# Moving the stick-breaking product from VectorE to GpSimd and dealing out the weight splits anew

## The chip, the cores and the metric

The kernel runs on the 8 cores of one Trainium2 chip, in one launch. Its time is the device time of the slowest core, in microseconds. A core has TensorE (PE, with its weight loads as PEld), VectorE (DVE), ScalarE (ACT), GpSimd (POOL) and SyncE (SP), whose queue issues all the loads and stores here. Each engine works through its own list of instructions in order, and they meet through semaphores.

## The reference

One layer of an encoder step for 1024 prompt frames and 32 sample frames of width 1024. The input projection feeds two branches; both are projected, gated and added, then comes a SwiGLU FFN, with an RMS norm ahead of and behind each half. The branch that the change touches is the stick-breaking one:

```python
def sb_attend(q, k, v, q_pos0):
    z = einsum('bqhd,bkhd->bhqk', q, k) * SCALE
    log_fail = where(vis, log_sigmoid(-z), 0.0)
    log_w = z + cumsum(log_fail, axis=3, reverse=True)
    w = exp(where(vis, log_w, NEG))
    return einsum('bhqk,bkhd->bqhd', w, v)
```

In the kernel the keys lie in reverse order, so that a weight is sigmoid(z) times the running product of sigmoid(-z) over the keys ahead of it.

## The kernel before

Each core owns 128 prompt frames and 4 sample frames. It computes keys and values for all frames, and queries, gates, branch, output projection and FFN for its own 132. Matrix products are made exact enough by splitting: a weight tile (`w_raw`, 128x1024 f32, 112 of them behind the first ones, loaded by SP in the order of use) becomes a high half in f16, made by ACT (`split_hi`, line 567), and the rest, a low half in f16, made by DVE (`split_lo`, line 1337). Three products of halves then make one.

PE starts with products of a tile of ones (`keep_busy`, line 876), which nobody reads, until the first activations are there. Then come the keys, the values and the last units of the projections, beside the attention. That middle part is written as a loop of slots, n = 0 to 15, over the list `ITEMS`: slots 0 to 3 are softmax attention of four pairs of heads, slot 4 the same for the sample, slots 5 to 8 and 10 to 13 stick-breaking attention of four pairs of heads (called the B slots), in two steps each: slots 5, 7, 10 and 12 take the near 512 keys, slots 6, 8, 11 and 13 the far 512, which go on from the last value of the near ones (`carried`). Slot 9 is the sample. Slots 14 and 15 only finish.

In slot n each engine has a fixed order:

- PE: scores of item n (`scores`, line 1155 for B); the first units of `BESIDE[n]` (pieces of the projections: V, K, Q, and the gates G); the transposes of item n-1 (`turn`, line 1176); the other units; the product of the turned weights of item n-1 with the values (`weigh`, line 1221). In slots 12 to 14 halves of the branch projection (lines 1094 and 1098) stand among them.
- ACT: the output of item n-2 (line 776); two sigmoids of item n, of z into `wgt` and of -z into `fail` (lines 746 and 747); the evictions of the first units; where `SPLITS[n]` is over 1, one `split_hi`; the copy of the turned weights of item n-1 out of PSUM (`turned_out`, line 768); the evictions of the other units; the rest of the `SPLITS[n]` high halves.
- DVE: the low half of the output of item n-2 (line 1533); for item n the scans of two heads (line 1520), in near slots a copy of the last column (line 1524), and the product of `wgt` with the scanned `fail` (line 1526), which releases the transposes of slot n+1; then the low halves, as many as ACT made high ones, and odd jobs: differences of keys (lines 1399 and 1544), of queries (line 1453), `own_scale` (lines 1600 to 1604) in slot 5, and `xog` (line 1593) in slots 12 and 13.
- POOL: in the softmax slots the product of weights and 1/sum (line 1723), two small copies of queries (lines 1734 and 1741), and nothing after that.

A scan is `dve.tensor_tensor_scan(f, f, f, ...)`, with both inputs the same tile in SBUF. A load of a tile waits for the low half of the tile that had its place.

After the slots come the branch projection, the sums with the gates, the output projection (line 1279), a norm, and the FFN, in which DVE's low halves run without a gap.

Of the kernel before, what the change touches and what calls it, by code (L numbers as in the profile page):

```python
# [8 lines left out]
ALU = mybir.AluOpType  # L9
# [85 lines left out]
EARLY = {12: ([], [0]), 13: ([], [1]), 14: ([2, 3], [4])}  # L95
UNITS = BEFORE + [u for parts in BESIDE for part in parts for u in part]
OWN_UNITS = [u for u in UNITS if u[0] in "QG"]
SPLITS = [1, 1, 1, 1, 2, 1, 2, 2, 2, 2, 2, 1, 2, 1, 2]
FIRST_SPLITS = 11


# [65 lines left out]
def build(nc, x_list, x_own, w_stream, gains, consts, sinks, rel_bias, onehot, cache_ka, cache_va, cache_kb,  # L167
# [3 lines left out]
    with ExitStack() as outer:  # L171
# [386 lines left out]
        def _(act):  # L558
# [220 lines left out]
            for n in range(N_ITEMS + 2):  # L779
                if n >= 2:  # L780
                    item_out(n - 2)
                if n < N_ITEMS:
                    item(n)
                first, second, *third = BESIDE[n] if n < len(BESIDE) else ([], [])
                for unit in first:
                    unit_out(*unit)
                splits = SPLITS[n] if n < len(SPLITS) else 0
                if splits > 1:
                    split_hi(w_next)
                    w_next = next_split(w_next)  # L790
                    splits -= 1
                if 1 <= n < 3:
                    for c in range(3):
                        k_first(n - 1, c)
                if 1 <= n <= N_ITEMS:
                    turned_out(n - 1)
                if ("Q", 7) in first:
                    q_first(qb_hi[:, 2:4, :], range(6, 8), 2)
                for unit in sum(third, second):
                    unit_out(*unit)  # L800
                for _ in range(splits):
                    split_hi(w_next)
                    w_next = next_split(w_next)
# [70 lines left out]
        @block.tensor  # L874
        def _(pe):

            def keep_busy(to, count):


                pe.wait_ge(ones_ready, 1)  # L880
                for _ in range(count):
                    pe.matmul(to[:, 0:OWN], ones[:, 0:P], ones[:, :], start=True, stop=True)  # L882

            def early_first(p, k):

# [21 lines left out]
                for p in range(2):  # L907
                    early_rest(p, k)

            keep_busy(bank[3][:, 0, :], 22)  # L910
            for p in range(2):
                for k in range(2):
                    early_first(p, k)
# [366 lines left out]
                last.then_inc(used, 1)  # L1280
            pe.wait_ge(summed, KT)
            added_sum(0)
            keep_busy(turn_bank[:, 0, :], 10)

            firsts = [(f, n) for f in range(2) for n in range(2)]
            for f, n in firsts:
# [46 lines left out]
        def _(dve):  # L1333
# [171 lines left out]
            def stick(n):  # L1505

                kind, t = ITEMS[n]
                m = sticks(n)
                dve.wait_ge(z_read, z_reads(n))
                if kind == "Bs":  # L1510
                    f, w = fail_s[:, :], wgt_s[:, :]
                    dve.tensor_tensor_scan(f[:, 1:], f[:, 1:], f[:, 1:], 1.0, ALU.mult, ALU.min).then_inc(scanned, 1)
                    dve.wait_ge(scanned, m)
                    dve.tensor_tensor(w, w, f[:, 0:BKEYS], ALU.mult).then_inc(w_ready, 1)
                    return
                at_, far = 513 * (t % 2), t % 2
                need(dve, carried, far * (t // 2 + 1))
                for head in range(2):
                    f = fail[:, head, 1 + at_:513 + at_]
                    done = dve.tensor_tensor_scan(f, f, f, fail[:, head, 513:514] if far else 1.0, ALU.mult, ALU.min)  # L1520
                done.then_inc(scanned, 1)
                dve.wait_ge(scanned, m)
                if not far:
                    dve.tensor_copy(fail[:, :, 513:514], fail[:, :, 512:513]).then_inc(carried, 1)
                w = wgt[:, n % 2, :].rearrange("p (a k) -> p a k", a=2)
                dve.tensor_tensor(w, w, fail[:, :, at_:at_ + 512], ALU.mult).then_inc(w_ready, 1)

            def out_rest(n):

# [181 lines left out]
        def _(pool):  # L1711
# [27 lines left out]
            for a in range(2):  # L1739
                rows = slice(a * HD, (a + 1) * HD)  # L1740
                pool.tensor_copy(qz_b[rows, :, DQ * a:DQ * (a + 1)], q32[rows, 4:8, P:]).then_inc(qz_ready, 1)
                pool.wait_ge(qz_ready, a + 3)


def bucket(rel):

# [118 lines left out]
```

## Time and profile before

| | us |
|---|---|
| three runs | 323.79, 324.3, 326.74; median 324.3 |
| the profiled execution's own time | 324.42 |
| its span on the slowest core (core 5) | 322.3 |
| spans of the eight cores | 320.4 to 322.3 |
| busy in the span: PE, DVE, ACT, POOL | 307.6, 261.7, 214.3, 9.1 |

A row of the timeline gives the start in microseconds from the start of the span, how long it took, the engine and line, the operation, what is written from what, and how many such instructions are merged (x). In brackets stands how long the engine sat idle before it and what released it. A DVE instruction's record overlaps the next one's by some 0.08 us when both are ready.

### The profile page before, as it was taken

How to read it: one execution, taken by the hardware profiler on the slowest of the kernel's cores; microseconds unless marked ns; L12 is line 12 of the kernel's file. 1: busy time of each engine (PE TensorE's matmuls, PEld its weight loads, DVE VectorE, ACT ScalarE, POOL GpSimd, SP SyncE). 2: the span in 40 equal slices, each digit the busy share in tenths (PEclk: the TensorE clock that was granted, in tenths of full speed). 3: DMA queues.
4: the chain of work that ended last, by engine and by line, in shares of the span. 5: the costliest groups of instructions: out<-in, count | busy, mean ns of one | idle time of the engine just before them, and what ended most of it. 6: DMA issues, size and time to landing. Idle time of an engine off the chain costs nothing.

```text
span 322.3 us, 8804 instructions; the slowest of 8 cores (320.4 to 322.3 us)
## 1 busy us (share of the span) xinstructions
PE 307.6 (95%) x3765; PEld 279.8 (87%) x3765; DVE 261.7 (81%) x373; ACT 214.3 (66%) x349; POOL 9.1 (3%) x17
## 2 busy tenths in 40 slices
PE   8999999999999999999999899999999999999991
PEld 8998878789886776888898789998999999999991
DVE  1798999876665755799987798889699999989954
ACT  3898745295644553889756879532888888789911
POOL 0000000001101110200000000000000000000000
PEclk9999999999999999999999999999999999999997
DMA  6995358795720225794999679699999999999201
GB/s 170 303 329 182 123 199 82 87 281 161 232 62 8 67 65 181 240 278 147 289 318 343 219 208 298 231 282 320 315 316 298 342 333 338 328 313 324 84 2 67
DMA packets 22014, 70.61 MB, mean 219 GB/s; under 512 B 2776, under 2 KB 5400, under 8 KB 21976
## 3 DMA queue, kind: packets, MB, share of 16 engines
q1 hardware_dynamic: 21976, 70.05, 71.2%
q8 instruction: 30, 0.49, 0.6%
q14 instruction: 8, 0.07, 0.1%
HBM read 68.26 MB, written 1.79 MB: 217 GB/s over the span
## 4 chain that ended last, share of the span: by engine, by line
PE 67%; DVE 21%; ACT 8%; issue 4%; ACTq 0%; DVEq 0%
DVE w L1337 11%; PE bank L1004 10%; PE bank L983 7%; PE bank L1068 7%; PE bank L1059 7%; PE bank L1007 5%; PE bank L891 5%; PE bank L1279 4%; PE bank L882 3%; PE bank L898 2%; PE bank L1221 2%; PE bank L1155 2%; ACT w L567 2%; PE bank L1094 2%; DVE fail L1520 1%
## 5 line engine op out<-in xcount | busy, mean ns | idle before, releaser
L1337 DVE SCALAR_TENSOR_TENSOR w<-w_raw,w 128x1024 f16<-128x1024 f32 x100 | 118.7, 1217 | 6.6 <-ACT w L567 6.6
L567 ACT ACTIVATE w<-w_raw 128x1024 f16<-128x1024 f32 x100 | 101.4, 1053 | 1.6 <-DMA w_raw<-in_w_stream 1.2
L1004 PE MATMUL bank<-xn,w 128*128 128x132 f16 x960 | 65.0, 220 | 0.0
L1004 PEld LDWEIGHTS bank<-xn,w 128*128 128x128 f16 x960 | 57.5, 97 | 1.7 <-issue 1.1
L1007 PE MATMUL bank<-xn,w 128*128 128x132 f16 x480 | 37.7, 220 | 0.0
L1007 PEld LDWEIGHTS bank<-xn,w 128*128 128x128 f16 x480 | 30.2, 97 | 0.0
L983 PE MATMUL bank<-w,x 128*128 128x256 f16 x192 | 22.7, 273 | 1.6 <-issue 1.0
L1004 PE MATMUL bank<-act,w 128*128 128x132 f16 x352 | 23.8, 220 | 0.0
L1068 PE MATMUL bank<-x,w 128*128 128x384 f16 (+1 forms) x144 | 22.5, 313 | 0.0
L1520 DVE TENSOR_TENSOR_SCAN fail<-fail 128x512 f32<-128x512 f32 x16 | 19.1, 1238 | 4.0 <-ACT fail L747 4.0
L983 PEld LDWEIGHTS bank<-w,x 128*128 128x128 f16 x192 | 18.0, 98 | 5.0 <-issue 1.2
L1059 PE MATMUL bank<-w,x 128*128 128x256 f16 x192 | 21.8, 273 | 0.0
L1004 PEld LDWEIGHTS bank<-act,w 128*128 128x128 f16 x352 | 21.2, 97 | 0.1
L1059 PEld LDWEIGHTS bank<-w,x 128*128 128x128 f16 x192 | 18.5, 98 | 2.7 <-issue 0.2
L1068 PEld LDWEIGHTS bank<-x,w 128*128 128x128 f16 x144 | 14.0, 98 | 7.0 <-issue 0.2
L635 ACT ACTIVATE x<-x_raw,gain_lift 128x1056 f16<-128x1056 f32 x8 | 9.4, 1178 | 9.4 <-DVE x L1411 9.3
L1353 DVE SCALAR_TENSOR_TENSOR x_lo<-x_raw,gain,x_hi 128x1056 fp32r<-128x1056 f32 x8 | 10.5, 1312 | 5.8 <-ACT x_hi L579 5.8
L1279 PE MATMUL bank<-m,w_raw 128*128 128x132 f32 x128 | 14.6, 276 | 0.0
L1279 PEld LDWEIGHTS bank<-m,w_raw 128*128 128x128 f32 x128 | 14.5, 190 | 0.0
L1007 PE MATMUL bank<-act,w 128*128 128x132 f16 x176 | 13.9, 220 | 0.5 <-DVE w L1337 0.5
L814 ACT ACTIVATE sq<-bank 128x132 f32<-128x132 f32 x16 | 4.5, 283 | 14.6 <-PE bank L1279 7.3
L768 ACT ACTIVATE wt<-bank 128x512 f32<-128x512 f32 x20 | 11.1, 600 | 2.2 <-PE bank L1176 2.2
(229 smaller groups left out, 509.0 us busy)
## 6 DMA issues: line engine op xcount, KB each, us to landing
w_raw<-in_w_stream SPq DMA_DIRECT2D x114, 512.0 KB, 8.6
x_raw<-in_x_list SPq DMA_DIRECT2D x8, 528.0 KB, 10.1
bias<-rel_scratch SPq DMA_DIRECT2D x1, 1024.0 KB, 19.6
out_kb<-k_near SPq DMA_DIRECT2D x1, 576.0 KB, 4.1
own<-in_x_own SPq DMA_DIRECT2D x1, 528.0 KB, 5.0
w_raw<-in_w_stream SPq DMA_DIRECT2D x4, 128.0 KB, 7.7
w_raw<-in_w_stream SPq DMA_DIRECT2D x2, 256.0 KB, 9.6
ckb<-in_cache_kb SPq DMA_DIRECT2D x1, 512.0 KB, 5.7
```

The source lines that it names most:

```text
L567: act.activation(w16[:, w_place(i), 0, :, :], w_raw[raw_place(i)][:, :, :], ACT.Copy, scale=W_LIFT).then_inc(w_hi_done, 1)
L768: act.activation(wt[:, n % 2, 4 * j:4 * j + 4, :], turn_bank[:, j, :].rearrange("p (m q) -> p m q", m=4), ACT.Copy).then_inc(wt_out, 1)
L891: pe.matmul(k_bank(p, c)[:, 0:width], w[:, p, k, :], x_hi[:, k, at_:at_ + width], start=(k == 0 and m == 0), stop=False)
L983: last = pe.matmul(v_bank(t)[0:r, :].rearrange("r (n d) -> r n d", n=2), x16[:, k, xm, OFF[t]:OFF[t] + r], w16[:, T_V:T_V + 2, wm, k, :], ...
L1004: pe.matmul(acc_of(s), w16[:, place, 0, s, :], x[:, m, k_of(s), :], start=first_of(s) and m == 0, stop=False)
L1007: last = pe.matmul(acc_of(s), w16[:, place, 1, s, :], x[:, 0, k_of(s), :], start=False, stop=last_of(s) and not wait_rest)
L1059: last = pe.matmul(to[0:r, 0:2 * P].rearrange("r (n d) -> r n d", n=2), x16[:, k, xm, OFF[n]:OFF[n] + r], w16[:, w_place(T_V_MORE):w_place ...
L1068: last = pe.matmul(to[:, 0:width], w16[:, w_place(i), wm, k, :], x16[:, k, xm, at_:at_ + width], start=(k == 0 and m == 0), stop=(k == KT ...
L1279: last = pe.matmul(acc(e), w_raw[place][:, k, :], m32[:, k, :], start=(k == 0), stop=(k == KT - 1))
L1337: dve.scalar_tensor_tensor(w16[:, w_place(i), 1, :, :], w_raw[raw_place(i)][:, :, :], W_LIFT, w16[:, w_place(i), 0, :, :], ALU.mult, ALU.s ...
L1353: dve.scalar_tensor_tensor(x_lo[:, k, :], x_raw[:, k, :], gain[:, 0, k:k + 1], x_hi[:, k, :].bitcast(F32), ALU.mult, ALU.subtract).then_in ...
L1520: done = dve.tensor_tensor_scan(f, f, f, fail[:, head, 513:514] if far else 1.0, ALU.mult, ALU.min)
```

## The change

- `SPLITS` goes from 1, 1, 1, 1, 2, 1, 2, 2 to 1, 1, 1, 2, 3, 1, 1, 1 in slots 0 to 7 and stays the same behind them: the splits of slots 6 and 7 that came first there are made in slots 3 and 4, by ACT and by DVE.
- In ACT's order the `split_hi` that stood ahead of `turned_out` stands behind it (and behind the key and query casts). In DVE's order nothing of that kind is moved, so its low half waits for the later high half.
- `keep_busy` takes a width. The opening is 6 products of 512 columns (one column of ones repeated by a step of 0) instead of 22 of 132. The second use keeps its 10 products of 132 columns. A f32 product is two instructions in the records.
- The product of `wgt` and `fail` of the B slots and of slot 9 leaves DVE for a new function `weighted` on POOL, in a loop behind all that POOL did before. It waits for the scan; in far slots for `carried` as well. On DVE the wait for its own scan is left only in near slots, ahead of the copy, which now waits for the product of the item before too, because that product reads the column.

```diff
--- before.py
+++ after.py
@@ -95,7 +95,7 @@
 EARLY = {12: ([], [0]), 13: ([], [1]), 14: ([2, 3], [4])}
 UNITS = BEFORE + [u for parts in BESIDE for part in parts for u in part]
 OWN_UNITS = [u for u in UNITS if u[0] in "QG"]
-SPLITS = [1, 1, 1, 1, 2, 1, 2, 2, 2, 2, 2, 1, 2, 1, 2]
+SPLITS = [1, 1, 1, 2, 3, 1, 1, 1, 2, 2, 2, 1, 2, 1, 2]
 FIRST_SPLITS = 11
 
 
@@ -785,10 +785,6 @@
                 for unit in first:
                     unit_out(*unit)
                 splits = SPLITS[n] if n < len(SPLITS) else 0
-                if splits > 1:
-                    split_hi(w_next)
-                    w_next = next_split(w_next)
-                    splits -= 1
                 if 1 <= n < 3:
                     for c in range(3):
                         k_first(n - 1, c)
@@ -796,6 +792,10 @@
                     turned_out(n - 1)
                 if ("Q", 7) in first:
                     q_first(qb_hi[:, 2:4, :], range(6, 8), 2)
+                if splits > 1:
+                    split_hi(w_next)
+                    w_next = next_split(w_next)
+                    splits -= 1
                 for unit in sum(third, second):
                     unit_out(*unit)
                 for _ in range(splits):
@@ -874,12 +874,14 @@
         @block.tensor
         def _(pe):
 
-            def keep_busy(to, count):
+            def keep_busy(to, count, width):
 
 
                 pe.wait_ge(ones_ready, 1)
+                one = ones[:, 0:1]
+                wide = bass.AP(tensor=one.tensor, offset=one.offset, ap=[list(one.ap[0]), [0, width]])
                 for _ in range(count):
-                    pe.matmul(to[:, 0:OWN], ones[:, 0:P], ones[:, :], start=True, stop=True)
+                    pe.matmul(to[:, 0:width], ones[:, 0:P], wide, start=True, stop=True)
 
             def early_first(p, k):
 
@@ -907,7 +909,7 @@
                 for p in range(2):
                     early_rest(p, k)
 
-            keep_busy(bank[3][:, 0, :], 22)
+            keep_busy(bank[3][:, 0, :], 6, 512)
             for p in range(2):
                 for k in range(2):
                     early_first(p, k)
@@ -1280,7 +1282,7 @@
                 last.then_inc(used, 1)
             pe.wait_ge(summed, KT)
             added_sum(0)
-            keep_busy(turn_bank[:, 0, :], 10)
+            keep_busy(turn_bank[:, 0, :], 10, OWN)
 
             firsts = [(f, n) for f in range(2) for n in range(2)]
             for f, n in firsts:
@@ -1508,10 +1510,8 @@
                 m = sticks(n)
                 dve.wait_ge(z_read, z_reads(n))
                 if kind == "Bs":
-                    f, w = fail_s[:, :], wgt_s[:, :]
+                    f = fail_s[:, :]
                     dve.tensor_tensor_scan(f[:, 1:], f[:, 1:], f[:, 1:], 1.0, ALU.mult, ALU.min).then_inc(scanned, 1)
-                    dve.wait_ge(scanned, m)
-                    dve.tensor_tensor(w, w, f[:, 0:BKEYS], ALU.mult).then_inc(w_ready, 1)
                     return
                 at_, far = 513 * (t % 2), t % 2
                 need(dve, carried, far * (t // 2 + 1))
@@ -1519,11 +1519,10 @@
                     f = fail[:, head, 1 + at_:513 + at_]
                     done = dve.tensor_tensor_scan(f, f, f, fail[:, head, 513:514] if far else 1.0, ALU.mult, ALU.min)
                 done.then_inc(scanned, 1)
-                dve.wait_ge(scanned, m)
                 if not far:
+                    dve.wait_ge(scanned, m)
+                    need(dve, w_ready, m - 1)
                     dve.tensor_copy(fail[:, :, 513:514], fail[:, :, 512:513]).then_inc(carried, 1)
-                w = wgt[:, n % 2, :].rearrange("p (a k) -> p a k", a=2)
-                dve.tensor_tensor(w, w, fail[:, :, at_:at_ + 512], ALU.mult).then_inc(w_ready, 1)
 
             def out_rest(n):
 
@@ -1741,6 +1740,22 @@
                 pool.tensor_copy(qz_b[rows, :, DQ * a:DQ * (a + 1)], q32[rows, 4:8, P:]).then_inc(qz_ready, 1)
                 pool.wait_ge(qz_ready, a + 3)
 
+            def weighted(n):
+
+                kind, t = ITEMS[n]
+                pool.wait_ge(scanned, sticks(n))
+                if kind == "Bs":
+                    pool.tensor_tensor(wgt_s[:, :], wgt_s[:, :], fail_s[:, 0:BKEYS], ALU.mult).then_inc(w_ready, 1)
+                    return
+                at_ = 513 * (t % 2)
+                if t % 2:
+                    pool.wait_ge(carried, t // 2 + 1)
+                w = wgt[:, n % 2, :].rearrange("p (a k) -> p a k", a=2)
+                pool.tensor_tensor(w, w, fail[:, :, at_:at_ + 512], ALU.mult).then_inc(w_ready, 1)
+
+            for n in range(FIRST_B, N_ITEMS):
+                weighted(n)
+
 
 def bucket(rel):
```

## Rows read from the trace of the kernel before

**Rows 1.** Page, its first line.
```profile
span 322.3 us, 8804 instructions; the slowest of 8 cores (320.4 to 322.3 us)
```

**Rows 2.** Stretch, us, busy PE PEld DVE ACT POOL (count), clock, DMA share, GB/s.
```profile
140.00:146.00 6.00, 5.52 (x79) 4.98 (x77) 5.96 (x7) 4.54 (x8) 0.00 (x0) 1.00 1.00 278
```

**Rows 3.** Waits: engine, line, what was waited for: us in all, times, longest.
```profile
PE bank L1221 <- ACT wt L768: 2.3, 4, 0.8
ACT w L567 <- DMA w_raw<-in_w_stream: 1.2, 2, 1.0
```

**Rows 4.** Products: durations in ns least/median/most, first and last start in us.
```profile
L1526 DVE TENSOR_TENSOR wgt<-wgt,fail x8: 1217/1221/1226, 136.0 to 189.5; 128x1024 f32<-128x1024 f32 x8
L1723 POOL TENSOR_TENSOR wgt<-wgt,st x4: 1106/1174/1174, 88.2 to 115.6; 128x512 f32<-128x512 f32 x4
```

**Rows 5.** DVE and GpSimd, by start: start us, us, engine, line, operation [idle before].
```profile
87.95 0.44 DVE L1394 TENSOR_TENSOR k_near<-k_near,rstd_bc 128x288 f32<-128x288 f32 x1
88.18 1.11 POOL L1723 TENSOR_TENSOR wgt<-wgt,st 128x512 f32<-128x512 f32 x1 [6.61 <-DVE st L1503]
88.31 1.40 DVE L1394 TENSOR_TENSOR ktmp<-ktmp,rstd_bc 128x384 f32<-128x384 f32 x1
89.63 0.54 DVE L1394 TENSOR_TENSOR ktmp<-ktmp,rstd_bc 128x384 f32<-128x384 f32 x1
96.34 0.17 DVE L1503 RECIPROCAL st<-st 128x2 f32<-128x2 f32 x1
96.59 1.17 POOL L1723 TENSOR_TENSOR wgt<-wgt,st 128x512 f32<-128x512 f32 x1 [7.30 <-DVE st L1503]
```

**Rows 6.** Copies of 64x16 on GpSimd: durations in ns least/median/most, starts.
```profile
L1734 POOL COPY qz_a<-q x2: 189/192/195, 81.1 to 81.4; 64x16 f32<-64x16 f32 x2
L1741 POOL COPY qz_b<-q x2: 1053/1056/1059, 133.8 to 134.9; 64x16 f32<-64x16 f32 x2
```

**Rows 7.** Slot 3, in order of time, DVE and ACT.
```profile
115.12 0.16 DVE L1501 TENSOR_TENSOR st<-st 128x2 f32<-128x2 f32 x1 [1.06 <-ACT st L730]
116.38 0.60 ACT L768 ACTIVATE wt<-bank 128x512 f32<-128x512 f32 x1
```

**Rows 8.** Slots 5 to 7, in order of time, DVE and then PE.
```profile
133.61 2.33 DVE L1520 TENSOR_TENSOR_SCAN fail<-fail 128x512 f32<-128x512 f32 x2
138.66 0.22 DVE L1600 TENSOR_SCALAR own_scale<-own_scale 128x132 f32<-128x132 f32 x1
140.16 2.45 DVE L1520 TENSOR_TENSOR_SCAN fail<-fail 128x512 f32<-128x512 f32 x2
138.14 1.04 PE L1176 MATMUL bank<-cst,wgt 128*128 128x128 f32 x8
141.05 1.09 PE L1221 MATMUL bank<-wt,v 128*64 128x128 f32 x16 [0.48 <-ACT wt L768]
144.75 1.04 PE L1176 MATMUL bank<-cst,wgt 128*128 128x128 f32 x8
```

**Rows 9.** Slots 12 to 14, in order of time, DVE and then PE.
```profile
179.81 2.34 DVE L1520 TENSOR_TENSOR_SCAN fail<-fail 128x512 f32<-128x512 f32 x2 [1.81 <-ACT fail L747]
182.14 1.09 PE L1221 MATMUL bank<-wt,v 128*64 128x128 f32 x16 [0.81 <-ACT wt L768]
190.81 1.09 PE L1176 MATMUL bank<-cst,wgt 128*128 128x128 f32 x8 [0.38 <-DVE wgt L1526]
```

**Rows 10.** Warm-up by stretches (L882 alone), and the first wait for x_lo.
```profile
1.00:4.00 3.00, 2.92 (x13) 1.00 0.56 93
8.00:9.00 1.00, 1.00 (x11) 1.00 0.71 205
11.70 0.43 PEld L898 LDWEIGHTS bank<-x_lo,w_hi 128*128 128x128 f32 x3 [0.37 <-DVE x_lo L1353]
```

**Rows 11.** The end, stretches as in rows 2.
```profile
315.00:316.00 1.00, 0.55 (x3) 0.30 (x2) 0.00 (x0) 0.68 (x3) 0.00 (x0) 1.00 0.00 0
317.00:318.00 1.00, 0.00 (x0) 0.00 (x0) 0.93 (x3) 0.00 (x0) 0.00 (x0) 0.87 0.00 0
```

## The prediction

> **What bounds the kernel now.** I first read the spans of the cores: 320.4 to 322.3 us, so core 5, which the page shows, stands for all [rows 1]. Its own time is 324.42 us, 2.1 beyond its span; the median of the runs shown is 324.3, so the sum is made against 324.4 and carries over to the median unchanged. Next a stretch of six microseconds in the B slots, where most of the change lies: PE is busy 5.5 of 6 and DVE 5.96 [rows 2]. So two engines are near their limit at once, and a wait appears wherever one falls behind the other. The waits of PE say where: 2.3 us in four waits for the copy of the turned weights [rows 3], 0.38 us in one wait for the product [rows 9]. Taking the product off DVE could at best return the 0.4; taking ACT's split out of the way could return the 2.3. Beyond the last B slot PE works on without a gap, so a delay of the slots should reach the end one for one. Transfers don't decide: ACT waited for a weight tile 1.2 us in the whole run [rows 3], and the delayed low halves only hold back loads that are that much ahead.
>
> **The product on GpSimd.** No row shows it at 128x1024. DVE needs 1.22 us for it. GpSimd takes 1.11 to 1.17 for 128x512 with two inputs [rows 4]; twice that, 2.35, is the upper end. In the row of 1.11 it started 0.1 us before DVE's previous instruction had ended, while DVE's next, the first ktmp product, took 1.40 where its twin right after took 0.54 [rows 5]. So DVE stood for 0.85 us and went on at about 89.16, just before GpSimd's end at 89.29. I read this as a shared read path that one instruction holds: 0.85 us for 512 columns, 1.70 for 1024, and a product that takes about 1.9 in all. Its lower end is 1.7. The other direction is shown too: copies of 64x16 took 0.19 us where DVE left them alone and 1.05 each beside the two scans [rows 6]. Scan, low half (L1337), k-type differences and xog all have two inputs in SBUF, so each product should block DVE 1.70 where its own cost it 1.14 (1.22 less the 0.08 by which records overlap). DVE is not relieved but loaded by some 0.55 us a slot.
>
> The Trainium skill (SBUF — State Buffer, Who interferes with whom) says the same of a DVE instruction with two SBUF inputs against a GpSimd one that reads: the second to issue blocks until the first ends. By that rule the trace agrees (1.40 against 0.54). The skill's price (GPSIMD Engine Reference, Elementwise — side-by-side cycle accounting) is 4.5 us for 2048 columns, hence as an estimate 2.25 here; with it the forecast below would be about 330.
>
> **Who gets there first.** A scan's end releases GpSimd after 0.08 us (a reciprocal that ends at 96.51 releases the product of 96.59 [rows 5]), while DVE's next ready instruction starts 0.08 before the record of the last one ends. In the slots of near keys (5, 7, 10, 12) DVE waits for its own scan and copies the carry, so GpSimd is first. In 6, 8, 11, 13 nothing holds DVE: where the high half is already there, the low half (1.14) goes ahead of the product and the product ends 1.14 later. By the times below that is so in slots 6 and 13.
>
> **Slot by slot**, as offsets to the rows:
> - Slots 3 and 4. One split more in each. In slot 3 DVE's low half now waits behind ACT's copy of the turned weights (ends 116.98) and a split, to about 118.0, and holds softmax_end(3), due at 115.12, to 119.2 [rows 7]. GpSimd's product for slot 3 then ends near 121 and is turned behind a K unit of slot 4, whose other K unit lies ahead of slot 5. PE's K units cover all of it; without that cover it would cost up to 4 us. Slot 4 now ends with two splits after the K unit instead of one, and the table load and sigmoids of slot 5 stand behind them: +0.95.
> - Slot 5. The scan starts at 134.49 rather than 133.61 (fail's sigmoid ends 0.1 before the scan now, 0.95 later then) and ends at 136.8; product 136.9 to 138.8. PE wants it at 138.14 [rows 8]: +0.8. The copy of the turned weights no longer waits for a split, so of the 0.48 wait ahead of weighing 0.45 comes back: +0.35.
> - Slot 6. DVE is blocked to 138.6, then the low part of q 0.35, low half 1.14 and the own_scale chain 1.5 (138.66 to the scan at 140.16 in the rows): the scan runs 141.7 to 144.15. High half 20 is ready by 142.7, so the low half goes first, to 145.2, product to 147.1. PE turns at 147.15 against 144.75: offset +2.4, a stall of 2.05 us.
> - Slots 6 to 8. Two more waits of the same kind, 1.0 of the 2.3 together, vanish with the split moved behind the copy: +1.4. The next products have slack: that of slot 7 ends near 151.2, wanted near 152.9; those of 8, 10 and 11 are no worse.
> - Slot 12. The wait of 0.81 at 182.14 shrinks by 0.75: +0.65.
> - Slots 12 and 13, the chain that decides [rows 9]. The scan starts at 179.81 + 1.4 = 181.2 and ends at 183.55; product holds DVE from 183.65 to 185.35; two low halves (2.28) to 187.6; xog 1.1 to 188.7; an output's low half 0.2; scan 2.4 to 191.3; low half 35, ready since 189.2, to 192.4; product 1.9 to 194.3. Turned at 194.35, was 190.81: offset +3.55, a stall of some 3 us for PE.
> - Slot 14. Both splits now follow the turned weights; DVE's last low half and with it the low half of the last output end about 0.4 later against PE than before: +3.95.
>
> **The ones.** 44 halves of 132 columns become 12 of 512: 5.8% more columns. A piece takes 0.22 us at first (13 in the 2.92 us to 4.00) and about 0.11 by 8.00 (11 touch that microsecond); 5.8% more at the faster rate ends the warm-up about 0.24 us later. But PE's weight loads then wait 0.37 us at 11.70 for x_lo [rows 10], which swallows it: 0, with ends 0 and +0.25. If that wait were gone, 0.24 would show.
>
> Sum: 324.4 + 3.95 + 0 = 328.3 us. With 1.7 for a product it is 327.9; with 2.35 (blocked 2.2) five blocked stretches on the path grow by 0.45: 330.5.
>
> **Rivals.**
> - GpSimd gets in first, always. For it: it did so at 88.3 against an instruction already queued [rows 5]. Against: there it had asked earlier. Slot 6 then costs +1.4, the deciding chain 1.14 less: 324.4 + 1.8 = 326.2.
> - No exclusion between scans or low halves and the product; the other side. Then DVE is free after the scan, slot 6's product ends at 144.4, ahead of 145.1, offsets are +0.35, then −0.62, −1.37, and +0.4 in slot 14: 323.5, within 1%. It decides as soon as a product and a low half really overlap. Rows 5 and 6 speak against it, though they show neither a low half being blocked nor a scan.
> - The clock falls in a new stall. PE was last busy at about 315.6, and the granted clock, 1.00 until then, averaged 0.87 from 317 to 318 [rows 11]; the longest idle time in the slots is 0.81 now [rows 9], and I forecast 2.05 and 3. The first pieces of ones show what half the rate means, 0.22 for 0.11 [rows 10]. A few microseconds so spent after the stall of slot 13 cost about 2: 330.3. The slowest of eight cores counts, which helps this one.
> - The reorder and the dealt out splits return more than the waits that I counted, and little of the stall appears: 321.
>
> **Chances.** Forecast 0.45, GpSimd first 0.18, no exclusion 0.12, clock 0.20, the last 0.05. The range leaves out the last, most of "no exclusion" and the far end of the long product: 324.9 to 330.8. A difference of 1% (3.2 us, about what a measurement here can tell) is passed by most of the forecast's own spread (327 to 329.5) and the clock: slower 0.58; within 0.36; faster 0.06.
>
> **What would show it.** After: low halves that take up to 2.8 us instead of 1.22 beside a GpSimd product; the product at 1.9 in slots 7 and 12 but about 3 in 6 and 13; PE's wait for wt gone and two new ones for the product of 2 and 3 us at the turns of slots 6 and 13; the 0.95 at slot 5's sigmoids; a warm-up 0.24 longer with x_lo's wait shorter by as much. Products near 1.2 with low halves at 1.22 beside them would prove me wrong, as would a PE idle time in the slots that stays near 2 to 3 us in all.

## The result and the profile after

The changed kernel takes 330.65 us (median; 329.87 to 331.07) against 324.39 for the kernel before in the same session: the ratio is 1.0178, with a 95% interval of 1.0147 to 1.021. It is slower, by 6.3 us where 3.95 were forecast. The profiled execution took 329.87 us. Executions in which one part of the chip was granted a lower clock than the rest are left out of every time and ratio, and each ratio is against the kernel before in the same session: 324.39 us here, 337.36 beside the first experiments, 325.61 beside the last ones, and 324.1 beside the four in the middle, for which two or three executions each are too few to give a ratio.

The page of the changed kernel, its first line and the line of busy times:

```profile
span 328.1 us, 8747 instructions; the slowest of 8 cores (325.6 to 328.1 us)
...
PE 309.1 (94%) x3733; PEld 276.0 (84%) x3733; DVE 263.9 (80%) x364; ACT 213.6 (65%) x349; POOL 28.6 (9%) x26
```

The product left DVE's list, yet DVE's busy time rose from 261.7 to 263.9: what stands in it is time held up. The waits say where PE lost it. Changed kernel, waits in us in all, times, longest:

```profile
PE bank L1178 <- POOL wgt L1754: 6.3, 4, 2.9
...
PE bank L1223 <- DVE o L1532: 1.1, 1, 1.1
...
ACT w L567 <- DMA w_raw<-in_w_stream: 0.9, 1, 0.9
```

The four waits for the turned weights [rows 3] are gone, 2.3 us; in their place stand four for the product and one for an output's low half. The one wait of ACT for a weight tile is 0.9 us, where two took 1.2 before, so the transfers are not where the time went.

To place the loss, I took from each trace when PE starts the marked work of a slot, in microseconds behind the scores of slot 5, as the median of the eight cores. "Turn n" is the first transpose of item n (turn 13 falls in slot 14), "out" the start of the output projection. The kernels in the lower lines are the experiments below. In most lines the cores agree within 0.1 us up to turn 13; in "product alone" and "product in halves" they don't, and the median then stands between two groups of cores.

```
                          turn 5  turn 6  scores 8  scores 13  turn 13   out
before                      9.00   15.61     19.54      54.03    61.67   72.35
changed                    10.32   18.41     21.85      55.35    66.45   78.51
ones alone                  9.00   15.61     19.54      54.03    61.67   72.36
product alone               9.44   17.53     20.97      56.93    67.35   80.00
all but the product         9.07   15.75     19.13      51.84    60.17   71.40
order alone (twice)         9.00   15.06     18.44      51.58    59.91   71.13
fills for products          9.85   15.96     19.34      52.05    60.05   71.28
DVE waits for product      10.32   17.52     20.95      54.05    64.25   76.28
product in halves          11.44   18.97     22.37      56.58    67.94   80.28
order, xog in slot 11       9.00   15.06     18.44      51.58    58.84   70.06
the same, old slot 14       9.00   15.06     18.44      51.57    58.83   69.51
```

"Out" is 6.16 us later in the changed kernel, and the two whole runs differ by 6.26. The scores of slot 5 start at 128.22 us in the changed kernel and at 128.15 before (medians; single cores lie from 127.1 to 129.1), and from "out" to the end both take 120.84. So the slots hold all of it, and nothing is given back behind them.

**The product and what it holds up.** Changed kernel, the groups of the product and of the low halves: in the first, shortest, median and longest duration in ns; in the second, busy us in all, then mean ns, then idle time ahead.

```profile
L1754 POOL TENSOR_TENSOR wgt<-wgt,fail x8: 2180/2313/3072, 136.6 to 192.1; 128x1024 f32<-128x1024 f32 x8
```
```profile
L1339 DVE SCALAR_TENSOR_TENSOR w<-w_raw,w 128x1024 f16<-128x1024 f32 x100 | 127.7, 1309 | 14.9 <-ACT w L567 14.9
```

Changed kernel, timeline of slots 5 to 8 (start, us, engine), DVE and then POOL:

```profile
136.88 3.20 DVE L1339 SCALAR_TENSOR_TENSOR w<-w_raw,w 128x1024 f16<-128x1024 f32 x1
...
143.87 1.20 DVE L1339 SCALAR_TENSOR_TENSOR w<-w_raw,w 128x1024 f16<-128x1024 f32 x1
146.04 3.25 DVE L1520 TENSOR_TENSOR_SCAN fail<-fail 128x512 f32<-128x512 f32 x2 [0.97 <-ACT fail L747]
...
155.97 4.31 DVE L1339 SCALAR_TENSOR_TENSOR w<-w_raw,w 128x1024 f16<-128x1024 f32 x2
```
```profile
136.57 2.43 POOL L1754 TENSOR_TENSOR wgt<-wgt,fail 128x1024 f32<-128x1024 f32 x1 [2.77 <-DVE fail L1520]
144.03 3.07 POOL L1754 TENSOR_TENSOR wgt<-wgt,fail 128x1024 f32<-128x1024 f32 x1 [5.03 <-DVE fail L1520]
149.37 2.19 POOL L1754 TENSOR_TENSOR wgt<-wgt,fail 128x1024 f32<-128x1024 f32 x1 [2.27 <-DVE fail L1520]
156.13 3.07 POOL L1754 TENSOR_TENSOR wgt<-wgt,fail 128x1024 f32<-128x1024 f32 x1 [4.57 <-DVE fail L1520]
```

Each way round is there. At 136.57 the product was first: the low half of 136.88 took 3.20 and ended at 140.08, about one low half (1.2) behind the product's end at 139.00. At 143.87 the low half was first: it took its 1.20, and the product took 3.07, of which 2.03 lie behind the low half's end at 145.07. While that product ran, until 147.10, the pair of scans stood too: 3.25 us where a pair takes 2.34. Nothing was faster for being side by side. Alone, the product takes 2.19.

**The stalls of PE and the clock.** Changed kernel, PE at the turns of items 5, 6 and 13, and the work behind the last; then two stretches of three microseconds with the columns of [rows 2]:

```profile
139.05 1.09 PE L1178 MATMUL bank<-cst,wgt 128*128 128x128 f32 x8 [1.15 <-POOL wgt L1754]
...
147.15 1.09 PE L1178 MATMUL bank<-cst,wgt 128*128 128x128 f32 x8 [1.66 <-POOL wgt L1754]
...
189.68 1.09 PE L1223 MATMUL bank<-wt,v 128*64 128x128 f32 x16 [1.06 <-DVE o L1532]
...
195.20 1.27 PE L1178 MATMUL bank<-cst,wgt 128*128 128x128 f32 x8 [2.91 <-POOL wgt L1754]
...
197.72 1.89 PE L1223 MATMUL bank<-wt,v 128*64 128x128 f32 x16
```
```profile
195.00:198.00 3.00, 2.80 (x24) 2.54 (x26) 1.09 (x4) 2.09 (x4) 0.14 (x1) 0.66 0.92 298
198.00:201.00 3.00, 3.00 (x41) 2.76 (x40) 2.56 (x3) 2.32 (x4) 0.00 (x0) 0.77 1.04 313
```

After the stall of 2.91 us the weighing of item 13 took 1.89 where that of item 12 took 1.09, and the granted clock, 1.00 until then, averaged 0.66 and 0.77: PE ran at 1.2 GHz for part of that time and was back at 2.4 GHz in the stretch from 201, where the mean is 1.00 again. Six of the eight cores show it: from turn 13 to "out" they take 12.06 us. On cores 5 and 6 the same stretch takes 11.23. Same program, same stall, and the difference, 0.83 us, is the price of the clock here.

### The profile page after: what moved, and what is told of

The parts are those of the page before. It is cut to its first block, busy times and chain, and to the rows that moved or that the text cites. A ratio compares the mean times of both kernels' runs of the same rounds, so it can differ in the third digit from the quotient of the medians.

```text
span 328.1 us, 8747 instructions; the slowest of 8 cores (325.6 to 328.1 us)
## 1 busy us (share of the span) xinstructions
PE 309.1 (94%) x3733; PEld 276.0 (84%) x3733; DVE 263.9 (80%) x364; ACT 213.6 (65%) x349; POOL 28.6 (9%) x26
## 4 chain that ended last, share of the span: by engine, by line
PE 59%; DVE 22%; issue 7%; ACT 6%; DMA 2%; POOL 2%; POOLq 1%; SPq 0%; ACTq 0%; DVEq 0%
DVE w L1339 12%; PE bank L1006 9%; PE bank L985 7%; PE bank L1070 7%; PE bank L1061 7%; PE bank L1009 5%; PE bank L1281 4%; PE bank L893 4%; DVE fail L1520 3%; DMA x_raw<-in_x_list 2%; PE bank L900 2%; POOL wgt L1754 2%; PE bank L1096 2%; PE bank L1178 2%; PE bank L1223 1%
## 5 line engine op out<-in xcount | busy, mean ns | idle before, releaser
L1339 DVE SCALAR_TENSOR_TENSOR w<-w_raw,w 128x1024 f16<-128x1024 f32 x100 | 127.7, 1309 | 14.9 <-ACT w L567 14.9
L1520 DVE TENSOR_TENSOR_SCAN fail<-fail 128x512 f32<-128x512 f32 x16 | 20.1, 1298 | 5.3 <-ACT fail L747 5.3
L1006 PE MATMUL bank<-act,w 128*128 128x132 f16 x352 | 23.8, 220 | 0.0
L1754 POOL TENSOR_TENSOR wgt<-wgt,fail 128x1024 f32<-128x1024 f32 x8 | 20.4, 2549 | 38.3 <-DVE fail L1520 38.3
L1178 PE MATMUL bank<-cst,wgt 128*128 128x128 f32 x80 | 11.1, 278 | 6.3 <-POOL wgt L1754 6.3
L1178 PEld LDWEIGHTS bank<-cst,wgt 128*128 128x128 f32 x80 | 8.9, 141 | 7.1 <-POOL wgt L1754 7.0
```

The lines of the kernel that those rows point to most:

```text
L1006: pe.matmul(acc_of(s), w16[:, place, 0, s, :], x[:, m, k_of(s), :], start=first_of(s) and m == 0, stop=False)
L1178: last = pe.transpose(turn_bank[:, j, m * P:(m + 1) * P], wgt[:, n % 2, at_:at_ + P], ident)
L1339: dve.scalar_tensor_tensor(w16[:, w_place(i), 1, :, :], w_raw[raw_place(i)][:, :, :], W_LIFT, w16[:, w_place(i), 0, :, :], ALU.mult, ALU.s ...
L1754: pool.tensor_tensor(w, w, fail[:, :, at_:at_ + 512], ALU.mult).then_inc(w_ready, 1)
```

## The experiments

My theory was that GpSimd's product and VectorE's operations with two operands in SBUF run one at a time, so that the product costs DVE more than it relieves it of, and that in far slots it ends behind a low half. The rivals were a cost in the order of ACT, in the split counts or in the ones; traffic of POOL's writes or just a slower product, rather than exclusion; and the clock.

**The ones alone**

```diff
-            keep_busy(bank[3][:, 0, :], 22)
+            keep_busy(bank[3][:, 0, :], 6, 512)
```

> The wide ones alone (6 products of 512 columns at the start), all else as before. If the 0.24 us that the warm-up grows is swallowed by the wait for x_lo, the time stays within 0.2 us of before (324.4). If the 0.4 us by which the changed kernel is late already at its first V product comes from the ones, the time rises by about 0.4 us. A time below before would mean that the clock rises earlier under wide products.

Measured: ratio 0.999 (0.9948 to 1.0032), and all marks of the table as before, 72.36 against 72.35. The marks count from slot 5, so they show only that nothing changes behind it. At the opening, the first product of the activations (with `x_hi`) starts at 8.44 us where it starts at 8.72 before, as medians of cores that lie from 7.6 to 9.4 and from 7.6 to 9.0. No cost of the ones can be seen; one of a few tenths would be hidden in this scatter.

**The product on GpSimd alone**, with the old order, the old splits and the old ones

```diff
-                dve.tensor_tensor(w, w, fail[:, :, at_:at_ + 512], ALU.mult).then_inc(w_ready, 1)
+            for n in range(FIRST_B, N_ITEMS):
+                weighted(n)
```

> The product on GpSimd alone, with the old order and the old dealing of splits. Exclusion (DVE stands while GpSimd reads, and the other way): DVE loses about 0.9 us a slot and had two low halves in slots 6 and 7, so the time rises more than with the whole change: +6 us or more, 330.5 to 332, with low halves of about 3.2 us beside a product. Mere slowness of GpSimd (2.2 us against 1.2, no exclusion): DVE is freed, PE's turns have 0.8 us of slack, so +0 to +1 us. Rival that the moved splits did the harm: no rise at all.

Measured: ratio 1.0257 (1.0181 to 1.0333), "out" at 80.00. Product alone, waits of PE:

```profile
PE bank L1178 <- POOL wgt L1754: 8.1, 4, 3.2
...
PE bank L1223 <- ACT wt L768: 1.3, 2, 0.8
```

The median of "out" is 7.65 us later than before, but the eight cores lie from 78.01 to 82.68, and two things are mixed in it. The clock fell on seven cores. On core 2, whose clock stayed at 1.00 in the slots, turn 13 comes at 67.34 and "out" at 78.01: the product alone costs 5.66 us there. The changed kernel takes 77.67 on its cores that kept the clock, 5.32 more than before, so the rest of the change gives only about 0.3 back. On cores 1, 3 and 6, with the same turn 13, "out" comes at 79.33 to 79.41: 1.3 to 1.4 us for the clock.

The other thing is slot 8 on cores 0, 4 and 5, where turn 8 comes 1.73 us later than on the others. Product alone, DVE and then POOL, on core 0 and then on core 1:

```profile
157.20 2.33 DVE L1339 SCALAR_TENSOR_TENSOR w<-w_raw,w 128x1024 f16<-128x1024 f32 x2
159.45 0.75 DVE L1514 TENSOR_TENSOR_SCAN fail_s<-fail_s 128x288 f32<-128x288 f32 x1
157.36 4.81 POOL L1754 TENSOR_TENSOR wgt<-wgt,fail 128x1024 f32<-128x1024 f32 x1 [4.87 <-DVE fail L1520]
```
```profile
157.91 4.31 DVE L1339 SCALAR_TENSOR_TENSOR w<-w_raw,w 128x1024 f16<-128x1024 f32 x2
158.07 3.07 POOL L1754 TENSOR_TENSOR wgt<-wgt,fail 128x1024 f32<-128x1024 f32 x1 [4.87 <-DVE fail L1520]
```

On core 1 the product gets in behind the first low half, as in the changed kernel. On core 0 it waits out both low halves and the scan of slot 9, none of them slowed, and takes 4.81 us. So an engine that waits is not always served at the end of the operation that it waits for. Among the traces here only this one shows it, in one slot on three cores.

**All but the product**

> Ones, order and splits of the change, the product left on DVE. If the product is the whole loss and the waits for the copy of the turned weights are regained (2.3 us in four, less 0.2 to 0.5 at slot 14), the time is 322.4 to 323.2. If the moved splits or the order cost anything of the 6.3 us, it is above 324.4.

This is the whole diff without the part of `weighted`. Measured: ratio 0.998 (0.9946 to 1.0013), "out" at 71.40, 0.95 ahead of before, less than the 1.2 to 2.0 us that I expected.

**ACT's order alone**, run twice

```diff
-                if splits > 1:
-                    split_hi(w_next)
...
                     turned_out(n - 1)
+                if splits > 1:
+                    split_hi(w_next)
```

> ACT's order alone: in slots with two splits the first comes behind the copy of the turned weights. All four waits of PE for that copy should go, +0.4 at slot 14: 322.3 to 322.8. Against that: DVE's low half of the same slot waits longer for its high half, and DVE is at 5.96 of 6 us; if that decides, no gain.

> The kernel before with ScalarE's order alone (turned weights out ahead of the first split's high half). In the earlier profile of this kernel the output projection's start lay 71.13 us behind the scores of slot 5 against 72.35 in the kernel before. Theory (the order alone is a gain of some 1.2 us in the slots, and all of it reaches the end): 323.2 us, ratio 0.996. Rival (what is gained in the slots is waited for again behind them, by the weights' transfers): 324.4 us, ratio 1.000. Rival (the other profile's 71.13 was one of a slower chip): 72.3 us and no gain.

Measured: "out" at 71.13 both times, 1.22 ahead; ratios 0.9969 (0.9935 to 1.0003) and 0.9942 (0.9919 to 0.9965). The first ratio alone could be 1; the second is clear of it. So the order is the good part. Against it, the new split counts (the difference to all but the product, which has the new ones as well) cost 0.27. From turn 13 to "out", however, both take 11.22 us where before takes 10.68: in slot 14 the order costs 0.54.

For the next four the marks in the traces decide.

**Fills for products.** GpSimd waits for the same scan and then fills the tile twice with a constant, so the product of weights and running fail is left out.

```diff
-                pool.tensor_tensor(w, w, fail[:, :, at_:at_ + 512], ALU.mult).then_inc(w_ready, 1)
+                pool.memset(w, 0.5).then_inc(qz_zero, 1)
+                pool.wait_ge(qz_zero, ...)
+                pool.memset(w, 0.5).then_inc(w_ready, 1)
```

> The changed kernel with the six-slot-long product of the B slots on GpSimd replaced by two fills of the same tile with a constant: it writes the same columns twice and reads nothing (the weights are then a constant; the small product of slot 9 stays). I expect some 2 us for the pair. If it is GpSimd's reading that stops DVE, the low halves beside it take 1.22 us, PE's waits at the turns of slots 6 and 13 are under 1 us, and the stretch from the scores of slot 5 to the output projection falls from 78.5 to 71 to 72.5 us. If it is writing or merely GpSimd's lateness that counts, it stays above 76 us.

Measured: "out" at 71.28; 323.04 us, against 331.08 for the changed kernel and 324.1 for the kernel before. Fills for products, the fills as a group, then three rows of DVE and two of POOL from its timeline:

```profile
L1754 POOL MEMSET wgt<- x8: 952/952/970, 136.9 to 187.1; 128x1024 f32 x8
```
```profile
142.73 1.23 DVE L1339 SCALAR_TENSOR_TENSOR w<-w_raw,w 128x1024 f16<-128x1024 f32 x1
145.77 2.34 DVE L1520 TENSOR_TENSOR_SCAN fail<-fail 128x512 f32<-128x512 f32 x2 [1.82 <-ACT fail L747]
148.15 1.00 DVE L1525 COPY fail<-fail 128x2 f32<-128x2 f32 x1
```
```profile
142.76 0.95 POOL L1754 MEMSET wgt<- 128x1024 f32 x1 [3.86 <-DVE fail L1520]
143.77 0.95 POOL L1756 MEMSET wgt<- 128x1024 f32 x1
```

GpSimd is busy 1.96 us from the scan's end, nearly the 2.19 of a product, in the same place, with twice the bytes written, and the low half beside it keeps its 1.23. From turn 6 to "out" this kernel takes 55.32 us, the changed one 60.10 (0.83 of it the clock). So neither GpSimd's latency nor its writes are the cost. What is left is that the product also reads. The copies of [rows 6], which read one tile and took 1.05 us beside scans in place of 0.19, point the same way.

**DVE waits for the product in far slots**

```diff
                 done.then_inc(scanned, 1)
+                if far:
+                    dve.wait_ge(w_ready, m)
```

> The changed kernel with one more wait: in slots 6, 8, 11 and 13 DVE starts its low halves only when GpSimd's product is done, so the product never stands behind a low half. If who gets there first costs what I said (1.14 us each in slots 6 and 13), the transposes of slot 6 start 0.9 earlier, 17.5 instead of 18.4 us after the scores of slot 5, those of slot 13 about 2 us earlier, the products of these slots take 2.2 us instead of 3.07, and the whole gains 2 us and more. If the product is served no sooner or DVE loses as much elsewhere, no gain.

Measured: turn 13 at 64.25 and "out" at 76.28, each 2.2 us ahead of the changed kernel: a wait was added, and the kernel is faster, 327.55 us against 331.08. DVE waits, timeline of DVE and POOL in slot 13:

```profile
193.34 1.22 DVE L1339 SCALAR_TENSOR_TENSOR w<-w_raw,w 128x1024 f16<-128x1024 f32 x1 [2.29 <-POOL wgt L1756]
```
```profile
191.13 2.17 POOL L1756 TENSOR_TENSOR wgt<-wgt,fail 128x1024 f32<-128x1024 f32 x1 [6.05 <-DVE fail L1520]
```

DVE's idle time of 2.29 costs nothing extra, as it would have been blocked anyway; but the product is 2.17 long, not 3.07, and PE's stall 2.02 instead of 2.91. This is what the place of the low half ahead of the product costs over slots 6, 8 and 13. The clock fell here too, on five of eight cores (12.06 against 11.23 on the others).

**Ten products of ones ahead of turn 13**

```diff
+                if n == N_ITEMS:
+                    pe.wait_ge(z_read, z_reads(N_ITEMS - 1))
+                    keep_busy(z_bank[:, 1, :], 10, OWN)
```

> The changed kernel with 10 products of ones (132 columns each, about 2.3 us) ahead of the transposes of slot 13, in a bank that is free, so that PE works in the stall of 2.9 us. If part of the loss is the clock that fell in that stall, the transposes start as late as before (66.5 us after the scores of slot 5), but the way from them to the output projection takes 10.7 to 10.9 us instead of 12.1, and the whole gains 1.2 us. If the longer way is due to waits for DVE, it gains nothing.

Measured, on the cores of the run with a granted clock of 0.99 (0, 1, 4 and 5): turn 13 at 66.45 behind the scores of slot 5, as in the changed kernel, and "out" at 77.68, so 11.23 between them, not 12.06; the kernel takes 329.2 us against 331.08. The 10.7 to 10.9 that I expected was too low, as the order of slot 14 stays in. Ones ahead of turn 13, PE on core 0, and a stretch as in [rows 2]:

```profile
191.01 2.50 PE L884 MATMUL bank<-ones 128*128 128x132 f32 x20
194.09 1.09 PE L1178 MATMUL bank<-cst,wgt 128*128 128x128 f32 x8 [0.58 <-POOL wgt L1757]
...
196.01 1.09 PE L1223 MATMUL bank<-wt,v 128*64 128x128 f32 x16
```
```profile
193.00:196.00 3.00, 2.31 (x25) 1.94 (x24) 1.99 (x4) 1.22 (x3) 1.03 (x1) 1.00 0.94 283
```

The weighing takes 1.09 again and the clock stays at 1.00. The wait for the product is as long, only spent on ones. So the clock is an addition of 0.83 us in "out", apart from the stall.

**The changed kernel again**

> The changed kernel once more, on the chip of the three others and for comparison with them: the stretch from the scores of slot 5 to the output projection again 78.5 us, the low halves blocked and the clock down in slot 14 as in its first profile.

Measured: every mark of the table within 0.01 of the first trace, "out" at 78.50. The clock fell on six cores again: from turn 13 to "out" two cores (1 and 6) take 11.23, five 12.0 to 12.1 and core 5, on which the clock was low for longer, 13.2: 1.97 us for the clock.

**The product in halves**, one head each

```diff
-                pool.tensor_tensor(w, w, fail[:, :, at_:at_ + 512], ALU.mult).then_inc(w_ready, 1)
+                pool.tensor_tensor(w[:, 0, :], w[:, 0, :], fail[:, 0, at_:at_ + 512], ALU.mult).then_inc(qz_zero, 1)
+                pool.wait_ge(qz_zero, ...)
+                pool.tensor_tensor(w[:, 1, :], w[:, 1, :], fail[:, 1, at_:at_ + 512], ALU.mult).then_inc(w_ready, 1)
```

> The changed kernel, with GpSimd's product of each far or near item cut in two, one head of 128x512 each, with a semaphore between them. Theory (GpSimd and VectorE's operations with two operands run one at a time, each held for the whole of one operation): each half takes 1.1 us when free; VectorE's operation that is ready gets in between the halves, so no low half is over 2.4 us long (3.2 in the changed kernel), but the product's second half stands behind it and the turns of slots 6, 8 and 13 come later by one VectorE operation, 0.6 to 1.2 us each: output projection at 79.5 to 81.5 us behind the scores of slot 5 (78.50 in the changed kernel), ratio 1.02 to 1.028. Rival (the two engines share bandwidth, and cutting changes nothing but 0.1 us of overhead): 78.6, and low halves up to 3.2 us. Rival (what counts is how long VectorE is kept away at a time, so shorter holds return time): 77.5 or less.

Measured: ratio 1.0227 (1.019 to 1.0264), "out" at 80.28. Halves, timeline of POOL and DVE in slot 5:

```profile
137.07 1.52 POOL L1754 TENSOR_TENSOR wgt<-wgt,fail 128x512 f32<-128x512 f32 x1 [2.77 <-DVE fail L1520]
138.67 1.95 POOL L1756 TENSOR_TENSOR wgt<-wgt,fail 128x512 f32<-128x512 f32 x1
```
```profile
137.38 2.30 DVE L1339 SCALAR_TENSOR_TENSOR w<-w_raw,w 128x1024 f16<-128x1024 f32 x1
139.60 1.11 DVE L1599 TENSOR_SCALAR own_scale<-own_scale 128x132 f32<-128x132 f32 x1
```

The low half comes in between the halves: it is done at 139.68, and the second half, asked for at 138.67 and 1.09 long when free, ends at 140.62. Turn 5 is 1.12 later than in the changed kernel, on all cores. From there the cores part: on four of them the clock fell behind the stall of 2.28 us at turn 5, and turn 13 comes at 67.60 to 67.67; on the others it comes at 68.20 to 68.22. Either way it is 1.15 to 1.77 later than in the changed kernel. Here the lock goes to the waiting engine at the end of an operation, and a shorter hold only lets more of DVE's queue in ahead of what PE wants.

**A better version: the order, and `xog` moved.** In the kernel before, `xog` (1.15 us) stands between the scans of slots 12 and 13, on the chain that decides. Here it is made in slot 11.

```diff
-                if n in (12, 13):
+                if n in (11, 13):
...
-                    for j in range(4 * (n - 12), 4 * (n - 12) + 4):
+                    for j in range(2 * (n - 11), 2 * (n - 11) + 4):
```

> The kernel before with ScalarE's order, and the four multiplications of 0.55 to 0.77 us each that VectorE makes in slot 12 for the gates (xog) moved to slot 11, where VectorE's low halves end earlier than TensorE needs them. Theory (VectorE's queue in slot 12 sets when the product of slot 12 and so the turn of item 12 comes, and slot 11 has slack): output projection at 70.1 us behind the scores of slot 5, 322.2 us, ratio 0.993. Rival (slot 11 has no slack on VectorE either, and the delay only moves one slot ahead): 71.1, as with the order alone, 323.2 us. Rival (slot 12's scores come late): 72.0.

Measured: turn 13 at 58.84 and "out" at 70.06, ratio 0.9929 (0.9903 to 0.9956). The scores of slots 12 and 13 start where they start with the order alone, so slot 11 had room for it, and 1.07 us is gained.

**And slot 14 in the old order**

```diff
+                if splits > 1 and n == N_ITEMS:
+                    split_hi(w_next)
...
                     turned_out(n - 1)
+                if splits > 1 and n < N_ITEMS:
+                    split_hi(w_next)
```

> As the run before, but slot 14 keeps the old order of ScalarE (the high half ahead of the turned weights), since the stretch from the transposes of item 13 to the output projection took 11.22 us with the new order and 10.68 with the old one. Theory (in the last slot it is the split units that TensorE waits for, not the turned weights): that stretch back to 10.7, output projection at 69.6 us behind the scores of slot 5, 321.7 us, ratio 0.992. Rival (the stretch is that long for what stands ahead of it): 11.2 and 322.2 us, as the run before.

Measured: "out" at 69.51, with 10.68 from turn 13 as before; 322.42 us (322.03 to 322.67) against 325.61 in the same session, ratio 0.9901 (0.9882 to 0.9919). This version beats the kernel before by 1%, clear of the noise, and the changed one by more. Order with `xog` moved and old slot 14, all that is left of PE's waits for weights, turned weights and outputs:

```profile
PE bank L1180 <- DVE wgt L1530: 0.2, 1, 0.2
```

## Why the prediction was right, and where it was not

The direction and the mechanism were right, and so were most of the places; the size was not: "out" came 6.16 us later where the sum had 3.95, and 330.65 us lies just below 330.8, the upper end of the range. The sum by its steps:

- **Exclusion.** Right. The low halves took up to 3.20 beside a product, and the scans are blocked as well, which [rows 5, 6] didn't show. The fills, which write only, leave low halves and scans alone; the halves show the lock passing over at the end of an operation. That is the rule of the Trainium skill (SBUF — State Buffer, Who interferes with whom): the second of the two to issue waits out the first. The trace agrees, both ways round. What I had not thought of is slot 8 of the product alone, where the product waited out three operations of DVE (4.81 us) on three cores.
- **The size of a product: this term was mis-sized.** I took 1.9 us with DVE blocked for 1.70, doubled from the single blocked row of [rows 5]. It is 2.19 alone, and 2.03 behind a low half. In slot 12 the two low halves behind the product took 4.34 us against 2.35 for the pair before, so DVE lost 1.99. The upper bound from [rows 4], 2.35, was nearer. It was wrong to read the size off how long DVE stood instead of off GpSimd's own durations. The Trainium skill (GPSIMD Engine Reference, Elementwise — side-by-side cycle accounting) gives 4.5 us for twice the columns, an estimate of 2.25 for these, and the measured 2.19 agrees with it.
- **Who gets there first.** Right for the low halves of slots 5, 6, 11 and 13. Missed for slot 8: there the high half was ready too, the low half of 155.97 went ahead and the product took 3.07. Its slack was used up, and PE stalled 0.58 us in the next slot.
- **Slots 5 to 13.** Turn 5 +1.32 (forecast +0.8), turn 6 +2.80 (+2.4), scores of slot 8 +2.31 (+1.9), of slot 13 +1.32 (+0.65): each too small by 0.4 to 0.7, from the longer product and slot 8. The stall at turn 6 was 1.66 us, forecast 2.05, as slot 5 had already lost more. The regained waits came as forecast, all four; with the order alone the scores of slot 13 come 2.45 us earlier (51.58 against 54.03).
- **The chain of slots 12 and 13.** Turn 13 came at +4.78, forecast +3.55. Changed kernel, DVE and POOL on core 0 in slots 12 and 13:

```profile
181.41 2.34 DVE L1520 TENSOR_TENSOR_SCAN fail<-fail 128x512 f32<-128x512 f32 x2 [1.15 <-ACT fail L747]
...
183.90 4.34 DVE L1339 SCALAR_TENSOR_TENSOR w<-w_raw,w 128x1024 f16<-128x1024 f32 x2
...
191.91 1.20 DVE L1339 SCALAR_TENSOR_TENSOR w<-w_raw,w 128x1024 f16<-128x1024 f32 x1
```
```profile
192.08 3.07 POOL L1754 TENSOR_TENSOR wgt<-wgt,fail 128x1024 f32<-128x1024 f32 x1 [6.05 <-DVE fail L1520]
```

  This core starts the scores of slot 5 at 128.73, the core of [rows 9] at 129.14, so 0.41 is added for the comparison. The scan starts at 181.82, forecast 181.2: 0.6 that earlier slots brought in. The next instruction behind the two low halves starts at 188.57 (188.16 on this core), forecast 187.6: 0.35 more, 0.29 of it the longer block. The product ends at 195.56, forecast 194.3: 0.15 more for the product and 0.15 in small steps between. In this chain I also missed a wait: the output's low half stands behind the blocked low halves, and PE waited 1.06 us for it at 189.68. It added nothing to "out", since PE stood later for the product anyway.
- **Slot 14.** 0.55 lost at 2.4 GHz (11.23 against 10.68), forecast 0.4. That it was the order is shown by the version with the old one, which takes 10.68.
- **The clock.** I held it for a rival with a chance of 0.20. It came true on top of the forecast: 0.83 us on six of eight cores, and the slowest core counts. It explains none of the stall, as the ones ahead of turn 13 show. The price was under the 2 us that I gave it, on most cores; core 5 of the repeat (1.97) and seven cores of the product alone (1.2 to 2.6) show that it can be more.
- **The splits and the ones.** The +0.95 of slot 5 came as +0.88: the scan starts 5.35 us behind the scores of slot 5, against 4.47. With the product on DVE the new split counts and the ones together cost 0.69 at turn 6 and 0.27 at "out". The ones cost 0, as forecast, but the working behind it is not confirmed. The warm-up should have been 0.24 longer and the wait for `x_lo` shorter by as much; the first product of the activations starts at 8.65 against 8.72, and six cores of either kernel still wait for `x_lo`, 0.4 us on most.

4.78 and 0.55 and 0.83 make 6.16. The missing 2.21 is 1.23 up to turn 13, 0.15 in slot 14 and 0.83 of the clock. The rival "GpSimd first always" falls: the low half went first in three slots, and the kernel that forces the other order is 2.2 us faster. Even that one is 3.13 later at "out" than the kernel before on the cores that kept their clock, more than the 1.8 that I gave this rival. "No exclusion" would have looked like the fills.

What stays open: why two cores of eight keep their clock through the same stall, and why in slot 8 of the product alone three cores serve the product two operations later than the other five.

## What to carry to other kernels

Before an elementwise product moves to GpSimd, look at what VectorE has queued at that moment. Where that had two operands in SBUF, the two ran one after the other here, and the price was GpSimd's duration (here 2.19 us) in place of VectorE's (1.22), on both engines. If it must be there, make sure that GpSimd gets in first; here a wait that idles VectorE was cheaper than no wait. And a change of three parts should be run part by part: here the order of ScalarE, the cheap part, was worth 1.2 us of "out" and was buried under the 5.7 us, and more with the clock, of the product.

## What the runs showed of the hardware beyond that

- A fill on GpSimd, which reads nothing, held up DVE's copy of 128x2 with one input for 0.83 us (1.00 at 148.15 against 0.17 elsewhere), though two-input operations beside such fills kept their time. It was so in three of the four near slots, and the low half behind the copy started while the copy's record still ran. In the run with halves a `TENSOR_SCALAR` of 128x132 took 1.11 beside the product, where the changed kernel, free of it, shows 0.22 at 140.01.
- The granted clock fell after idle times of 2.02 us (five of eight cores), 2.28 (four of eight, in the halves) and 2.91 (six of eight, twice) in the midst of dense work, and on no core after 1.66. It did so on some cores of one program and not on others.
- With 6 pieces of ones of 512 columns in place of 22 of 132 the first product of the activations starts no later (8.65 and 8.44 us against 8.72).
